# Moving a small table of per-token factors behind the first gate product of a feed-forward stage

## What was changed

In the three stages that need the table, its four matmuls are issued after the gate slab of group 1 instead of before it. A gate bank there counts as free once DVE has added its two halves ("gate sum"), no longer only when DVE has also multiplied the sum by the table ("gate"). The feed-forward without the table and the last stage, which has its own function, are unchanged.

```diff
--- before.py
+++ after.py
@@ -1022,22 +1022,24 @@
 
         def ffn_tensor(e, r, ready, turn, split_after, late=False):
             T = e.op
+            left = before_of(r) in FACTOR_LEFT
+            freed = lambda name: "gate sum" if left and name == "gate" else name
             for i in range(GROUPS):
                 if i == 0:
                     ffn_rows_tensor(e, r, ready, turn)
-                    if before_of(r) in FACTOR_LEFT:
-                        factor_tensor(e, r, ffn_product, ffn_gated)
                     continue
                 for o, name in enumerate(("gate", "up")):
                     key = (r, name, i)
                     e.wait_ge(*lo_cut.at(key))
                     for j in range(2):
-                        b, clear = banks.take((r, name, i, j), WORK4, [ffn_hidden.at(r, name, i, j)])
+                        b, clear = banks.take((r, name, i, j), WORK4, [ffn_hidden.at(r, freed(name), i, j)])
                         for point in clear:
                             e.wait_ge(*point)
                         m = halves_product(T, b, cut(key), j)
                         m.then_inc(ffn_product.step(*key, "spent" if j else 0), 1)
                     if i == 1 and o == 0:
+                        if left:
+                            factor_tensor(e, r, ffn_product, ffn_gated)
                         ffn_turn_tensor(e, r)
                 if late:
                     for s in late_steps(i):
```

## The computation

```python
D_MODEL, SEQ, DEPTH, D_FF = 1024, 256, 2, 2816

def rms_norm(x, w):
    xf = x.astype(jnp.float32)
    y = xf * lax.rsqrt(jnp.mean(xf * xf, axis=-1, keepdims=True) + NORM_EPS)
    return (y * w.astype(jnp.float32)).astype(x.dtype)

def swiglu(u, w_gate, w_up, w_down):
    return (jax.nn.silu(u @ w_gate) * (u @ w_up)) @ w_down

for l in range(DEPTH):
    h = swiglu(rms_norm(x, norm_pre[l, 0]), ffn1_gate[l], ffn1_up[l], ffn1_down[l])
    x = x + 0.5 * rms_norm(h, norm_post[l, 0])
...
    h = swiglu(rms_norm(x, norm_pre[l, 3]), ffn2_gate[l], ffn2_up[l], ffn2_down[l])
    x = x + 0.5 * rms_norm(h, norm_post[l, 3])
```

## Where the time went without the edit

| | |
|---|---|
| median of 3 runs | 1917.02 us (1916.3 to 1922.45) |
| profiled execution: time, span | 1920.87 us, 1919.1 us |
| PE busy | 1836.3 us, 96% of the span |
| DVE busy | 1123.7 us, 59% |
| ACT busy | 903.4 us, 47% |
| PE share of the chain that ended last | 82% |

### Profiler output for the unedited kernel

How to read it: one execution, slowest core, us unless ns; L and a number is a source line. 1 busy time by engine, 2 the same in 40 slices (tenths; PEclk the granted TensorE clock), 3 DMA queues, 4 the chain that set the end, 5 groups by cost and what they waited for, 6 DMA issues and landing times.

```text
span 1919.1 us, 27224 instructions
## 1 busy us (share of the span) xinstructions
PE 1836.3 (96%) x11562; PEld 1605.0 (84%) x11562; DVE 1123.7 (59%) x1576; ACT 903.4 (47%) x1330; POOL 251.3 (13%) x207
## 2 busy tenths in 40 slices
PE   5999999999999999999999999998999999989998
PEld 5888899997788888788899999687888887758887
DVE  4677585543576666665784554556665243357665
ACT  5556655351464455455574352355554235125442
POOL 0000036431000000000014542000000022120000
PEclk9999999999999999999999999999999999599999
DMA  9564543323545664665343323436655532026551
GB/s 325 190 206 137 150 154 89 91 79 113 191 142 181 193 194 159 204 201 186 111 154 110 110 67 121 159 105 209 194 182 162 165 111 67 1 77 209 190 184 66
DMA packets 210818, 284.90 MB, mean 148 GB/s; under 512 B 7896, under 2 KB 186249, under 8 KB 210569
## 3 DMA queue, kind: packets, MB, share of 16 engines
q1 hardware_dynamic: 210697, 283.15, 46.1%
HBM read 282.09 MB, written 1.05 MB: 148 GB/s over the span
## 4 chain that ended last, share of the span: by engine, by line
PE 82%; DVE 9%; ACT 5%; issue 2%; POOL 1%; DMA 1%; SPq 0%; DVEq 0%; POOLq 0%; ACTq 0%
PE psum L972 18%; PE psum L485 11%; PE psum L486 10%; PE psum L487 10%; PE psum L974 8%; DVE weights_lo L433 3%; PE psum L1447 3%; PE psum L1377 3%; PE psum L1393 3%; PE psum L1482 2%; ACT weights_hi L426 1%; PE psum L1382 1%; PE psum L971 1%; DVE arena L2058 1%; PE psum L1461 1%
## 5 line engine op out<-in xcount | busy, mean ns | idle before, releaser
L972 PE MATMUL psum<-x_hi_lo,weights_hi 128*128 128x512 f32 x1504 | 531.3, 401 | 2.9 <-DVE arena L1115 2.5
L433 DVE TENSOR_TENSOR weights_lo<-weight_ring,weights_hi 128x2048 fp32r<-128x2048 f32 x192 | 434.0, 2289 | 143.8 <-ACT weights_hi L426 143.8
L426 ACT CAST weights_hi<-weight_ring 128x2048 fp32r<-128x2048 f32 x192 | 359.7, 1907 | 27.1 <-DVE xnT L2196 10.3
L974 PE MATMUL psum<-x_hi_lo,weights_lo 128*128 128x256 f32 x1316 | 371.7, 282 | 0.0
L972 PEld LDWEIGHTS psum<-x_hi_lo,weights_hi 128*128 128x128 f32 x1504 | 277.0, 190 | 56.9 <-DVE weights_lo L433 2.7
L974 PEld LDWEIGHTS psum<-x_hi_lo,weights_lo 128*128 128x128 f32 x1316 | 251.4, 191 | 7.5
L978 ACT COPY arena<-psum 128x256 f32<-128x256 f32 x188 | 69.4, 372 | 274.6 <-PE psum L972 274.0
L485 PE MATMUL psum<-weights_hi,h_hi_lo 128*128 128x512 f32 x480 | 187.9, 391 | 1.7 <-DVE h_hi_lo L3040 1.1
L487 PE MATMUL psum<-weights_hi,h_hi_lo 128*128 128x512 f32 x480 | 186.8, 389 | 0.0
L486 PE MATMUL psum<-weights_lo,h_hi_lo 128*128 128x512 f32 x480 | 186.8, 389 | 0.0
L486 PE MATMUL psum<-weights_lo,x_hi_lo 128*128 128x256 f32 (+1 forms) x544 | 161.8, 298 | 0.0
(11 more groups left out here) (484 smaller groups left out, 3465.0 us busy)
## 6 DMA issues: line engine op xcount, KB each, us to landing
weight_ring<-in_ffn_gate SPq DMA_DIRECT2D x44, 1024.0 KB, 5.4
weight_ring<-in_ffn_up SPq DMA_DIRECT2D x44, 1024.0 KB, 5.5
weight_ring<-in_ffn_down SPq DMA_DIRECT2D x44, 1024.0 KB, 5.0
weight_ring<-in_w_in SPq DMA_DIRECT2D x44, 1024.0 KB, 5.8
weight_ring<-in_mlp_w SPq DMA_DIRECT2D x32, 1024.0 KB, 5.4
weight_ring<-in_w_out SPq DMA_DIRECT2D x12, 1024.0 KB, 5.0
weight_ring<-in_xattn_k SPq DMA_DIRECT2D x8, 1024.0 KB, 5.5
weight_ring<-in_xattn_v SPq DMA_DIRECT2D x8, 1024.0 KB, 5.3
```

The lines of the kernel that those rows point to most:

```text
L426: e.op.copy(hi_of(key), ring_t[:, slot_of(key), :]).then_inc(hi_cut.step(key), 1)
L433: e.op.tensor_tensor(w_lo[:, slot_of(key), :], ring_t[:, slot_of(key), :], hi_of(key).bitcast(F32), SUB).then_inc(lo_cut.step(key), 1)
L972: m = T.matmul(psum[:, b, :], part(0, k), flat(x_hl[:, k]), start=k == 0, stop=k == KD - 1)
L974: T.matmul(psum[:, b, 256:512], part(1, k), x_hl[:, k, 0, :], start=False, stop=False)
```

## Timing with the edit

The kernel now needs 0.55% more time.

| | before | after |
|---|---|---|
| median of the runs | 1917.04 us (5 runs, 1916.3 to 1922.45) | 1929.4 us (5 runs, 1926.8 to 1932.22) |
| profiled execution: time, span | 1920.87 us, 1919.1 us | 1932.22 us, 1930.4 us |

The ratio is 1.0055, with a 95% interval of 1.0039 to 1.007: slower, by 10.5 us if the ratio is taken of 1917.04 us. The ratio compares the means of the runs; the medians lie 12.4 us apart, because three of the five runs of the kernel before lie near 1917 us and two at 1920.97 and 1922.45 us.

What follows compares the result with a forecast made beforehand. PE was taken to bound the kernel; the table's move gains about nothing, and new waits in up 1 cost 3 x 3.0 = 9 us, so 1917 + 9 = 1926 us, range 1921 to 1933 us.

Steps and rivals of the forecast that it cites:

- The old gap stays: Before the first gate half: PE's 3.7 us wait moves here from the table's matmuls; PE still resumes at about 578.4.
- The table's own time: Behind the old gap: 0.8 us of table matmuls swap with gate work at low clock; gain at most 0.4 us a stage.
- The new waits: Halves of up 1: the first waits 1.9 us for its gate sum, the second 1.0 us more; PE 3.0 us late.
- The way by which the time would have stayed at about 1916 us: Up 1 not behind gate sums, or delay absorbed later; 0.4 us a stage gained; chances 0.13 same, 0.05 faster.
- Freeing the bank at the sum: Gate banks: release at the sum rather than after the table's multiply spares only 0.4 us of PE's delay.
- The clock: Behind the two new gaps: if they drop the clock again, up to 2.5 us a stage come on top.

## Review

### Why the prediction was right

**Main cause.** PE executes the gate slab and the up slab of group 1 ("gate 1", "up 1") as two half products each. Moving the table moved everything behind it one turn on or back in the rotation of four PSUM banks. The two half products of up 1, which follow the gate slab directly, used to get the table's bank, long free, and the bank of the first gate half. After the change they get the banks of the first and the second gate half, which are free only when DVE has added the halves' parts. PE, which bounds these stages, waits for both. The rotation alone shows it: with the table back ahead of the gate slab, in a bank outside the rotation, and the rotation moved on by one turn with no work in it, the kernel took 1.0052 times the time of before, the change itself 1.0055; with the table at its new place and the banks in their old order, 0.9988. In the traces the stretch from the transposes of the hidden values to the first down matmul grew by 10.15 us over the three stages in the changed kernel and by 10.15 us with the rotation alone.

**The old gap stays.** The prediction said that PE's 3.7 us wait for the release of a bank of group 0, which stood in front of the table, would now stand in front of the first gate half, since that comes to the same bank. It did: 3.80, 3.81 and 3.81 us, ended by the same DVE multiply.

**The table's own time.** The gain from moving the table's matmuls was put at about nothing, at most 0.4 us a stage, because the low clock behind the gap then covers gate work instead. From the end of the gap to the transposes the changed kernel is shorter by 0.19, 0.21 and 0.03 us. Right, and small.

**The new waits.** Forecast were 1.9 us before the first half and 1.0 us before the second, with PE 3.0 us late at the end. The first half starts 2.43 us after the transposes in place of 0.35, so 2.1 us late; 0.15 us of that lies between the end of the gate sum (590.84) and PE's start (590.99). Where the clock held, the second starts 3.59 us after the first, in place of about 2.86 (2.63 us to the start of the half's last matmul, and 0.23 us for that), so 0.7 us later still, with 0.56 us of idle time recorded. The first was put a little low, without those 0.15 us, and the second a little high: the half was taken to run 2.6 us, up to the start of its last matmul. With idle matmuls put into the first new gap the clock held in all three stages, and PE was 2.90 us late in each, and no later wait took it back. The way by which the time would have stayed at about 1916 us, that the halves of up 1 don't end up behind the gate sums, is excluded by PE's four waits for exactly these sums, 6.0 us in all.

**Freeing the bank at the sum.** Put at 0.4 us a stage. With the gate bank freed only after the multiply, as before the change, the wait was 2.28 us in place of 1.83, and the stretch from the transposes to the first down matmul 0.4 to 0.5 us longer.

**The clock.** This was the part left open, "up to 2.5 us a stage on top". The clock did fall inside up 1 in two of the three stages of the profiled execution, and cost only 0.7 us in each (9.64 and 9.68 us from the transposes to the first down matmul, against 8.94 where it held). The prediction doesn't say what its 2.5 us come from; half of the 4.9 us at the low clock that the trace before shows behind the old gap would give them. But the slowed half fills time in which its successor would have waited for the second gate sum anyway: where the clock fell, that second wait is gone. This is the term that was sized worst; with it the sum is 3 x 2.90 + 2 x 0.7 = 10.1 us, near the 10.5 us of the ratio, where 9 had been forecast without the clock. That the ratio comes so near is in part luck: the runs of one kernel spread over 7 us.

The Trainium skill's page "TensorE: Matmul & The Clock Gate", section "Part 1: The HAM clock gate", says that the low level is the default and that "activity releases the throttle". The trace fits: 0.50 inside up 1 behind the 1.8 us gap in two stages, and 1.00 there in all three when idle matmuls filled that gap. The Trainium skill's page adds, of the rise of the clock, that where it comes differs from run to run; the traces show more than that, since the same gap was followed by a fall in two stages of one execution and by none in the third.

### What to carry to other kernels

When buffers are handed out in rotation, the place of one small user is part of the order: moving it by a slab changes which finished work each later user waits for, so write down the rotation before and after, with the time at which each buffer comes free. If a piece is to be moved, take its buffer at the old point, and the order of the others stays; here that undid the slowdown. A buffer outside the rotation takes a turn out of it and so shifts the others too, unless the turn is kept. That order can be harmless: the stage without the table has it, and there the stretch from the transposes to the first down matmul takes 6.04 us in the changed kernel, with no wait. On an engine that bounds the kernel, price a new wait and the slower clock behind it together, not as a sum: the slowed work may only fill the next wait.

### What the runs showed that was not expected

The clock fell after a gap of only 1.8 us, and not in the gap but about 1.3 us after PE had started again: in the changed kernel's first stage PE resumes at 590.99, the granted clock is 1.00 up to 592.30, and the matmuls change from 0.40 to 0.63 us each between 592.1 and 592.6. The fall doesn't come each time. Over the changed kernel, the run with the rotation alone moved and the run with the later release, it came behind 5 of 9 such gaps (1.8 to 2.3 us); with the gap filled, behind none of 3. No run shows what decides it: in the changed kernel the gap began 3.7 us after an earlier low stretch had ended and the clock fell; with the rotation alone moved it began 3.1 us after one and the clock held.

The low stretch behind the old gap of 3.7 us is not of one length either. In the kernel before it ran past 5.7 us in two stages, and in the third it had ended after about 4 us, which makes that stage's stretch up to the transposes 7.72 us in place of 8.88. The times of one and the same kernel go with the clock. The 18 runs of the kernel before on one chip lie in two groups: 4 from 1915.76 to 1916.45 us with a mean granted clock of 0.983 to 0.985, and 14 from 1919.67 to 1922.8 us with 0.979 to 0.981. The low stretch of 10 us behind the last of the three stages, there in two of the six traces and worth 3.7 us or more, is of the size of the step between the groups; that it is the cause isn't shown, as the kernel before was traced once. This spread of 7 us is two thirds of the effect that was measured here. The ratio of 0.9988 for the new place with the old banks is within it, and whether that arrangement is truly faster than the kernel before stays open: the three stages are 0.6 us shorter in its trace (54.16 against 54.72 us, from the start of the old gap to the first down matmul), by shorter low stretches and in spite of its 0.4 us longer gaps.
